# First loads, value columns and attention order of a decoder layer on eight cores

### What is the reference?

```python
def layer(x, ...):                       # D_MODEL 2048, A_WIDTH 1024, 4 heads of 512, N_MEM 256
    xn = rmsnorm(x, norm_mix_g)
    u, v, bg, cg, xin, ga, gb = jnp.split(xn @ w_in, IN_SPLITS, axis=-1)
    v = layernorm(v, ln_v_g, ln_v_b)
    ...                                  # spatial gate, short convolution, merge
    h = x + merged @ w_mix_out
    h = h + cross_attn(rmsnorm(h, norm_x_g), k_mem, v_mem, w_q, w_x_out)
    h = h + jnp.square(jax.nn.relu(rmsnorm(h, norm_mlp_g) @ w_up)) @ w_down

def cross_attn(hn, k, v, w_q, w_xo):     # per sequence: sample tokens each have their own k, v (a cache)
    q = (hn @ w_q).reshape(n, t, X_HEADS, X_HEAD_DIM)
    s = jnp.einsum("bthd,bmhd->bhtm", q, k) * (X_HEAD_DIM ** -0.5)
    p = jax.nn.softmax(s, axis=-1)
    o = jnp.einsum("bhtm,bmhd->bthd", p, v).reshape(n, t, D_MODEL)
    return o @ w_xo
```

### What was edited?

Three parts. (a) x is loaded ahead of the constants; the first two slab buffers are loaded in four quarters with 512 value columns, and the `x` units multiply the seven tiles by 512 columns; the `v` units have 256-column groups s = 1 and 2 left, and tiles 7 and 8 at 512. (b) The key and value ring moves from M to rbc, CA and S, so its loads may start after mix unit 0; head 0's queries are cut into a sample part (`qs`, `qse`) and a prompt part, and its `k` units stand among its `q` units. (c) The prompt scores come in four parts of two tiles in a single bank, among the `pv` and `xo` units; `tp` follows among the last `xo` units, and `q` units are halved (`qa`, `q`) with `vv` units between the halves.

```diff
 def pe_order():
     o = [("x", k) for k in range(KC)]
-    for s in range(4):
+    for s in range(3):
...
-    o += [("q0a",), ("st", 1, 15), ("q", 0, 0), ("q", 0, 1), ("q", 0, 2), ("q", 0, 3)]
-    o += [("sp", 0, 0), ("sp", 0, 1)] + [("k", 0, b) for b in range(16)]
+    o += [("qs",), ("st", 1, 15), ("qse",)]
+    for c in range(4):
+        o.append(("q", 0, c))
+        o += [("k", 0, b) for b in range((0, 7, 10, 13)[c], (7, 10, 13, 16)[c])]
+    o += [("sp", 0, p) for p in range(4)]
     for h in range(1, 4):
-        o += [("ss", h - 1), ("q", h, 0), ("tp", h - 1), ("ts", h - 1), ("q", h, 1)]
-        o += [("vv", h - 1, b) for b in range(5)] + [("q", h, 2)]
-        o += [("vv", h - 1, b) for b in range(5, 10)] + [("q", h, 3)]
-        o += [("vv", h - 1, b) for b in range(10, 16)]
-        o += [("pv", h - 1, c) for c in range(4)] + [("sp", h, 0), ("sp", h, 1)]
+        n_vv = (0, 2, 2, 2, 2, 2, 3, 3) if h > 1 else (0, 0, 0, 4, 3, 3, 3, 3)
+        o.append(("ss", h - 1))
+        for i in range(8):
+            o.append(("q" if i % 2 else "qa", h, i // 2))
+            if i == 0:
+                o.append(("ts", h - 1))
+            if h == 1 and i in (1, 2):
+                o.append(("tp", 0, i - 1))
+            o += [("vv", h - 1, b) for b in range(sum(n_vv[:i]), sum(n_vv[:i + 1]))]
+        o += [("pv", h - 1, 0), ("pv", h - 1, 1), ("sp", h, 0), ("pv", h - 1, 2), ("pv", h - 1, 3)]
         for k in range(KC):
             o += [("xo", h - 1, k), ("k", h, k)]
-    o += [("ss", 3), ("tp", 3)] + [("pv", 3, c) for c in range(4)]
+            if k in (3, 6, 9):
+                o.append(("sp", h, k // 3))
+            if k in (13, 15):
+                o.append(("tp", h, (k - 13) // 2))
+    o += [("ss", 3)] + [("pv", 3, c) for c in range(4)]
...
+        kvr = [t[:, c:c + 512].bitcast(BF16) for t, c in (
+            (rbc, 0), (rbc, 512), (CA, 0), (CA, 512), (CA, 1024), (S, 1156), (S, 1668))]
...
         def _(e):                                   # SyncE's queue
-            for dst, src in ((ident_f[:, :], ident[:, :]), (gn[:, :, :], gains[:, :, :]), ...):
-                e.dma_start(out=dst, in_=src).then_inc(const_in, 16)
+            e.dma_start(out=gn[:, :, :], in_=gains[:, :, :]).then_inc(gn_in, 16)
             for k in range(KC):
+                if k == 3:
+                    e.dma_start(out=ident_f[:, :], in_=ident[:, :]).then_inc(ident_in, 16)
...
         def _(e):                                   # GpSimd's queue
+            for i in range(4):
+                if i >= 2:
+                    e.wait_ge(dve_op, DVE["X", 3 * i - 5])
+                e.dma_start(out=wbuf[:, i // 2, (i % 2) * 2048:(i % 2) * 2048 + 2048],
+                            in_=W["w_vx"][i // 2, :, (i % 2) * 2048:(i % 2) * 2048 + 2048]).then_inc(v_in[i], 16)
+            e.wait_ge(dve_op, DVE["X", 8])
...
-                need = PE[kv_units[i - NKV]] if i >= NKV else PE["mix", 15]
+                need = PE[kv_units[i - NKV]] if i >= NKV else PE["mix", 0]
...
                 if kind == "x":
                     k = u[1]
-                    if k == 0:
-                        e.wait_ge(dve_op, DVE["c", 5])
-                    wb = slab(("v", 0))
+                    if k % 4 == 0:
+                        e.wait_ge(v_in[k // 4], 16)
+                    wb = wbuf[:, 0:2, :].rearrange("p a (k n) -> p (a k) n", n=512)
                     e.wait_ge(dve_op, DVE["X", k])
                     for ti in range(7):
-                        e.matmul(vb_of(0, ti)[:, 0:256], lhsT=X[:, k, ti * P:(ti + 1) * P], rhs=wb[:, k, :], ...
+                        e.matmul(vb_of(0, ti), lhsT=X[:, k, ti * P:(ti + 1) * P], rhs=wb[:, k, :], ...
...
+                elif kind in ("qs", "qse"):
+                    ws = [slab(("q", 0, i)) for i in range(2)]
+                    e.wait_ge(act_op, ACT["xn", 1, 14 if kind == "qs" else 15])
+                    for k in (range(15) if kind == "qs" else range(15, KC)):
+                        for c in range(4):
+                            m = e.matmul(mb[0][:, c * P:(c + 1) * P], lhsT=ws[c // 2][:, k, (c % 2) * P:(c % 2 + 1) * P],
+                                         rhs=X2[:, k, NPR:TO], ...
...
                 elif kind == "sp":
+                    if h == 0:
+                        if p == 2:
+                            e.wait_ge(act_op, ACT["rs", 1])
+                        else:
+                            take_set(u)
+                    else:
+                        e.wait_ge(act_op, ACT["ex", h, 2 * p - 1] if p else ACT["osc", h - 1])
+                    for t in (2 * p, 2 * p + 1):
+                        o = sp_bank(h, p)[:, (t % 2) * 256:(t % 2) * 256 + 256]
```

More of the change, by code:

```diff
@@ L81, in pe_order @@
             o.append(("st", 2, k - 2))
-            o += [("vv", 3, b) for b in range(16) if 2 + (b * 14) // 16 == k]
+        if k >= 1:
+            o.append(("vv", 3, k - 1))
+    o.append(("vv", 3, 15))
     o += [("xs", 0), ("xs", 1), ("st", 2, 14), ("st", 2, 15), ("sts", 2), ("up", 0, 0), ("rb", 2, 0), ("rb", 2, 1),
@@ L122, in act_order @@
     o.append(("rs", 1))
-    o += [("ex", 0, t) for t in range(8)] + [("stc", 0)]
+    o += [("stc", 0)] + [("ex", 0, t) for t in range(8)]
     for h in range(1, 4):
-        o += [("sex", h - 1), ("tpc", h - 1), ("tsc", h - 1), ("osc", h - 1), ("pvc", h - 1, 0), ("pvc", h - 1, 2)]
-        o += [("ex", h, t) for t in range(8)] + [("stc", h)]
-    o += [("sex", 3), ("tpc", 3), ("pvc", 3, 0), ("pvc", 3, 2), ("tsc", 3)]
+        o += [("sex", h - 1), ("tsc", h - 1)]
+        if h == 1:
+            o += [("tpc", 0, 0), ("tpc", 0, 1)]
+        o += [("osc", h - 1), ("pvc", h - 1, 0), ("pvc", h - 1, 2)]
+        o += [("ex", h, t) for t in range(8)] + [("tpc", h, 0), ("stc", h), ("tpc", h, 1)]
+    o += [("sex", 3), ("pvc", 3, 0), ("pvc", 3, 2), ("tsc", 3)]
     for k in range(KC):
@@ L139, in dve_order @@
 def dve_order():
-    o = [("c", i) for i in range(6)] + [("X", k) for k in range(KC)]
-    o += [("rc", 0), ("dg", 0), ("dgh",), ("rr",)]
+    o = [("c", i) for i in range(4)] + [("X", k) for k in range(KC)]
+    o += [("rc", 0), ("dg", 0), ("dgh",), ("c", 4), ("c", 5), ("rr",)]
     o += [("mn", q) for q in range(4)] + [("mrc",), ("mdg",)]
@@ L169, in dve_order @@
     o += [("r1", k) for k in range(KC)] + [("rc", 1)]
-    o += [("q", 0, c) for c in range(4)]
-    o += [("mx", 0, 0), ("nm", 0, 0), ("mx", 0, 1), ("nm", 0, 1), ("ri", 0), ("pn", 0)]
+    o += [("qs",)] + [("q", 0, c) for c in range(4)]
+    for p in range(4):
+        o += [("mx", 0, p), ("nm", 0, p)]
     for h in range(1, 4):
[L173 to L176, removed]
+        o += [("smx", h - 1), ("snm", h - 1)]
+        if h == 1:
+            o.append(("ri", 0))
+        o += [("sri", h - 1), ("spn", h - 1)]
+        if h == 1:
+            o.append(("pn", 0))
+        o += [("q", h, c) for c in range(4)]
+        o += [("pvc", h - 1, 1), ("mx", h, 0), ("nm", h, 0), ("pvc", h - 1, 3)]
+        for k in range(KC):
+            o.append(("xo", h - 1, k))
+            if k in (3, 6, 9):
+                o += [("mx", h, k // 3), ("nm", h, k // 3)]
+            if k == 11:
+                o += [("ri", h), ("pn", h)]
     o += [("smx", 3), ("snm", 3), ("sri", 3), ("spn", 3), ("pvc", 3, 1), ("pvc", 3, 3)]
@@ L189, in slab_order @@
 def slab_order():
-    o = [(("v", s), "w_vx", s, ("v", s, 8)) for s in range(4)]
+    o = [(("v", s), "w_vx", s, ("v", max(s - 1, 0), 8)) for s in range(4)]
     for n in CXBU:
@@ L236, in set_units @@
             o.append((u, "dve", ("r1", u[1])))
[L237 to L244, removed]
+        elif n == "qa" or (n == "q" and u[1] == 0):
+            o.append((("q", u[1], u[2]), "dve", ("q", u[1], u[2])))
+        elif n == "sp" and u[1] == 0 and u[2] != 2:
+            o.append((u, "act", ("ex", 0, 2 * u[2] + 1)))
         elif n == "pv":
@@ L294, in build_program, with slab_in, v_number, v_bank_reader @@
     slab_at = {s[0]: i for i, s in enumerate(slabs)}
+    def slab_in(i):
+        return 16 * (i // NB + (0 if i % NB < 2 else 1))
+    def v_number(s, ti):
+        return ti - 7 if s == 0 else 2 + 9 * (s - 1) + ti
+    def v_bank_reader(n):
+        if n < 6:
+            return ("vs", 0, n)
+        m = n - 6
+        return ("vs", 0, 7 + m) if m < 2 else ("vs", 1 + (m - 2) // 9, (m - 2) % 9)
     sets = set_units()
@@ L321, in build_program @@
         O = Mb[:, 4 * TO:8 * TO].rearrange("p (c t) -> p c t", c=4)
[L322 to L325, removed]
+        pn = Mb[:, 8 * TO:8 * TO + 2048].rearrange("p (t m) -> p t m", t=8)
+        expf = Mr[:, 5632:7680].rearrange("p (t m) -> p t m", t=8)
+        PT = Mb[:, 15360:15360 + 2 * TO].rearrange("p (a t) -> p a t", a=2)
+        expfs = Mr[:, 8832:9088]
         Zr = sb("Z", [P, 8 * TO])
@@ L395, in build_program @@
         const_in, lnv_in, mem_in = sem("const_in"), sem("lnv_in"), sem("mem_in")
+        gn_in, ident_in, wsp_in = sem("gn_in"), sem("ident_in"), sem("wsp_in")
```

(110 more changed lines are left out.)

78 lines of the change are left out of this document (40 added, 38 removed).

### What did one profiled run look like?

The page is one execution under the profiler, slowest core; times in us unless marked ns, Lnnn a source line. Parts: engine busy times, 40 slices in busy tenths (PEclk is TensorE's granted clock), DMA queues, the critical chain, the costliest instruction groups (busy, mean ns, idle before and its releaser), DMA issues.

```text
span 2412.5 us, 34907 instructions; the slowest of 8 cores (2394.2 to 2412.5 us)
## 1 busy us (share of the span) xinstructions
PE 2250.0 (93%) x15390; PEld 1394.4 (58%) x15390; DVE 640.5 (27%) x620; ACT 331.5 (14%) x520; POOL 146.3 (6%) x280
## 2 busy tenths in 40 slices
PE   3899999999999999679788899999999999999994
PEld 2766666666666666446454566666666666666662
DVE  1163433222233211114425511111111111111114
ACT  2530000000100122110101511001100110011110
POOL 0000000000000000112221000000000000000000
PEclk8899999999999999889999999999999999999997
DMA  8445455444454673967887433333333333333324
GB/s 191 124 80 102 82 104 99 85 79 90 75 100 84 132 182 63 143 106 123 136 138 129 75 70 70 70 63 64 68 70 70 70 70 66 63 66 70 71 53 157
DMA packets 50979, 226.32 MB, mean 94 GB/s; under 512 B 6032, under 2 KB 8592, under 8 KB 31760
## 3 DMA queue, kind: packets, MB, share of 16 engines
q0 software_dynamic: 39744, 188.76, 45.4%
q1 hardware_dynamic: 11088, 35.34, 4.6%
HBM read 400.63 MB, written 12.20 MB: 171 GB/s over the span
## 4 chain that ended last, share of the span: by engine, by line
PE 89%; DMA 5%; DVE 2%; ACT 1%; issue 1%; POOL 0%; SPq 0%; DVEq 0%; ACTq 0%; POOLq 0%
PE accA L497 41%; PE accB L497 40%; DMA Z<-xT 2%; DMA M<-cv 2%; PE accA L529 1%; PE mb L612 1%; PE mb L600 1%; PE accB L529 1%; DMA M<-ck 1%; DVE BIG L1259 1%; PE accA L736 1%; PE accB L736 1%; ACT S L900 0%; PE mb L504 0%; PE mb L671 0%
## 5 line engine op out<-in xcount | busy, mean ns | idle before, releaser
L497 PE MATMUL accB<-M,wbuf 128*128 128x384 bf16 x2208 | 372.4, 328 | 12.5 <-ACT S L900 10.5
L497 PE MATMUL accA<-M,wbuf 128*128 128x384 bf16 x2208 | 370.5, 327 | 6.2 <-ACT S L900 5.2
L497 PE MATMUL accA<-Z,wbuf 128*128 128x384 bf16 x1968 | 334.7, 331 | 1.5 <-DVE M L1185 1.5
L497 PE MATMUL accB<-BIG,wbuf 128*128 128x384 bf16 (+1 forms) x1920 | 324.2, 327 | 0.0
L497 PE MATMUL accA<-BIG,wbuf 128*128 128x384 bf16 (+1 forms) x1920 | 322.6, 326 | 1.2 <-ACT sts L878 1.2
L497 PE MATMUL accB<-Z,wbuf 128*128 128x384 bf16 x1872 | 311.8, 327 | 0.7 <-DVE M L1185 0.7
L497 PEld LDWEIGHTS accB<-M,wbuf 128*128 128x128 bf16 x2208 | 214.0, 98 | 153.1 <-issue 16.4
L497 PEld LDWEIGHTS accA<-M,wbuf 128*128 128x128 bf16 x2208 | 213.4, 98 | 145.4 <-issue 7.9
L497 PEld LDWEIGHTS accA<-Z,wbuf 128*128 128x128 bf16 x1968 | 194.6, 99 | 133.3 <-issue 10.3
L497 PEld LDWEIGHTS accB<-BIG,wbuf 128*128 128x128 bf16 x1920 | 187.9, 98 | 127.1 <-issue 1.7
L497 PEld LDWEIGHTS accA<-BIG,wbuf 128*128 128x128 bf16 x1920 | 187.5, 98 | 126.7 <-issue 1.4
(11 more groups left out here) (192 smaller groups left out, 1202.1 us busy)
## 6 DMA issues: line engine op xcount, KB each, us to landing
wbuf<-w_up POOLq DMA_DIRECT2D x32, 1024.0 KB, 8.2
wbuf<-w_down POOLq DMA_DIRECT2D x32, 1024.0 KB, 8.3
M<-ck POOLq DMA_DIRECT2D x64, 256.0 KB, 11.0
M<-cv POOLq DMA_DIRECT2D x64, 256.0 KB, 11.0
Z<-xT SPq DMA_DIRECT2D x16, 577.0 KB, 6.4
BIG<-xT SPq DMA_DIRECT2D x16, 576.0 KB, 30.8
y<-BIG SPq DMA_DIRECT2D x16, 576.0 KB, 5.4
wbuf<-w_cx POOLq DMA_DIRECT2D x8, 1024.0 KB, 9.6
```

Of the source, the lines that this page charges most:

```text
L497: m = e.matmul(a[:, t, 0:w], lhsT=wb[:, k0 + k, col:col + P], rhs=src[:, k0 + k, t * NW:t * NW + w], start=(k == 0), stop=(k == nk - 1))
```

### What were the times without the change?

| | before |
|---|---|
| time, median of 3 (us) | 2415.72 (2412.61 to 2415.98) |
| profiled execution: time / span of its slowest core (us) | 2414.05 / 2412.5 |
| spans of the eight cores (us) | 2394.2 to 2412.5 |
| busy PE / PEld / DVE / ACT (us) | 2250.0 / 1394.4 / 640.5 / 331.5 |
| chain that ended last, by engine | PE 89%, DMA 5%, DVE 2%, ACT 1% |
| DMA queue with the casts (software_dynamic) | 188.76 MB written, 45.4% of 16 engines |

### What was predicted before the run?

It took TensorE as the limit over the whole span, but DMA in the first 72 us and TensorE's waits in the attention; 24 (a), 14 (b) and 32 (c) sum to 70 us, giving 2346 us, range 2325 to 2372.

### Faster or slower?

The kernel now needs 3.1% less time.

The changed kernel takes 0.9689 of the time before (95% interval 0.9659 to 0.9719). The two executions that the ratio rests on took 2337.21 and 2342.07 us, against 2412.61 to 2415.98 us before. Two other executions (2595.39 and 2708.28 us) ran with the four cores of one die at a lower clock and are left out, as is one of the kernel before (2535.07 us), which is why a median over all four (2468.73 us) says nothing about the change. The profiled execution took 2337.21 us, its slowest core 2335.4 us; before, the slowest core of the profiled execution took 2412.5 us. The difference to be explained between the two traces is 77.1 us.

A forecast was written before the change was run, and what follows sets the result against it.

The forecast's parts named there:

- the three places: Start of the kernel, part (a), 24 us; head 0, part (b), 14 us; attention, part (c), 32 us.
- x ahead of the constants: First 72 us: x no longer queues behind constants and three full slabs; one slab fills unused 0.23 of DMA; 11 us.
- 512 columns in the x units: Value units: x units do twice the columns in spare TensorE time, so seven 256-column units leave the stretch; 13 us.
- Head 0's keys loaded during the mix stage, and its queries split: Head 0: 17.0 us of key waits and some 4 of low clock go, minus about 3 and 4 in costs; 14 us.
- the split queries: Head 0: a cost within part (b), splitting the queries takes about 3 us more.
- the four score parts: Head 0: a cost within part (b), four score parts with nothing between them take about 4 us.
- Scores among the output units: Attention: the 15.7 us of waits between scores and exponentials go, with some 6 us of low clock behind them.
- Values, half of 18.9 us: Attention: only half of the 18.9 us of value waits is taken back, as DMA loads limit a head.
- The last head's transposes out of the tail: End of the attention: the last head's transposes leave the tail; 4 us.
- Score parts hold up VectorE among the output units: Attention, xo units: score parts hold up VectorE there, a cost of minus 3 us.
- The forecast's own 81 us of loads in a head: Attention: at full share DMA moves 155 GB/s, so a head's 12.6 MB take 81 us, about TensorE's need.
- The way to the other side: Low-clock x units give back part (a), nine score parts each wait 5.2 us; near 2420 us; chance of slower 0.02.

### Why was the prediction right?

The main cause of the measured outcome: in the attention TensorE no longer stands waiting for keys, values and exponentials. From the start of head 0's queries to the first `up` unit the kernel before took 411.1 us and the kernel after 349.8, so 61.3 of the 77.1 us lie there; in the three whole heads between head 0 and the last output stage TensorE's idle time fell from 44.0 to 13.4 us and its busy time for the same products from 248.4 to 238.2 us, with the granted clock at 0.94 to 1.00 instead of 0.89 to 0.95. With the scores put back into one block alone these three heads took about 14 us longer, with the value products put back into bunches alone two of them 17.2 us, and with the first key loads held back alone head 0 took 11.8 us longer. Another 21.2 us come from the start, and 5.5 go back in the mix stage and the MLP.

The forecast was 2346 us, 70 less than before, within 2325 to 2372. The two executions took 2337 and 2342 us. The direction and the three places were right; the terms were these.

- *x ahead of the constants, 11 us.* Measured 6.4 us up to the first value unit (6.4 to 8.9 in the four traces that share this phase). The step that was mis-sized is "one slab moves behind most of x and fills the unused share of the DMA": that slab still came in the middle of x (one block took 13.2 us to land beside it, and TensorE stood 7.4 us). With the slab released only after the last block of x the value units began another 6.4 us earlier, and yet their stage ended 0.7 us later, since TensorE then waited 4.0 us for the slab and twice ran at a lower clock (3.1 us together). Up to its landing the DMA share was 0.90 in that kernel, 0.98 at the end, part of it for loads that were not wanted yet; so the bytes leave little room, but whether a better order gains something stays open.
- *512 columns in the x units, 13 us.* Measured 14.8 us in the value units. Seven units of 256 columns are gone, at 1.75 us each (as the later ones run) 12.2 us; the rest is that the first three units took 7.8 us before, at a low clock after the gaps in x, where three such units take 5.2 at full clock. This is read from the two traces; it was not tried alone.
- *Head 0's keys loaded during the mix stage, and its queries split, 14 us.* Measured 15.0 us in head 0. The size was right, the reason only in part: the ring has seven buffers, so only seven of the head's sixteen keys can load during the mix stage, and in the kernel before the first seven were not waited for at all; the 17.0 us were waits for the others. These went because the keys are now used among the query units, which gives the ring time to refill. With the first loads held back until the mix stage's end the seven were wanted too early: 10.1 us of waits, head 0 55.8 us instead of 44.0. Early loads without the new place were not run. The costs were put too high: the split queries take about as long as before (four times 6.9 us and 3.6 for the sample part, against four times 7.8; 3 us more forecast), the four score parts waited 2.0 us (4 forecast). Left out of the sum was that the seven loads delay a weight slab of the mix stage: 3.3 us of wait in that trace, 0.2 to 2.1 in three others, none with the loads held back.
- *Scores among the output units, 15.7 us of waits and 6 of clock.* All of the 15.7 us in heads 1 to 3 went. With the scores back in one block, still in four parts, the three heads took about 14 us longer together, with waits of at most 2.7 us instead of 5.2. So the forecast named the right wait, but two things share in ending it: exponentials start after two tiles instead of six, and output units fill the rest.
- *Values, half of 18.9 us.* 8.7 us of waits remain, so the half was right for the total, but by luck. The reason given was that the loads of a head take 81 us, as long as TensorE's work on it. They do: heads 2 and 3 took 80.8 and 80.7 us, at a DMA share of 0.98 to 1.00 and with TensorE busy for 97% of the time. But these heads wait 1.4 and 1.2 us only; 6.2 us are in head 1, where the products start late. What ends the waits is the even use of the ring: with the products back in three bunches, heads 2 and 3 took 8.8 and 8.4 us longer, the DMA share over the head fell from 0.98 to 0.86, and to 0.51 in the part that used no buffer.
- *The last head's transposes out of the tail, 4 us.* Measured 5.5 us in the last output stage: the wait of 2.6 us behind the transposes is one of 0.7, and the four `pv` units after it take 1.0 us each instead of 1.3 to 1.9. This too is read from the two traces alone.
- *Score parts hold up VectorE among the output units, minus 3 us.* That did not come: the waits for VectorE there were 1.9 us, against 3.0 before.

In the three heads the forecast came to 28.2 us (15.7, 6, 9.5, minus 3) and the traces give 40.8: idle time down by 30.6, of which 15.7 are exponentials and 10.2 values, and 4.7 smaller waits that the forecast did not count; busy time down by 10.2 instead of 6. That is the largest error of the sum, 12.6 us. The forecast's own 81 us of loads in a head would have given more: from 96.3 and 95.5 us down to 81 is 15 us in each of heads 2 and 3, and 15.5 and 14.8 were measured. The early end of x was wrong by 4.6 us the other way, and 5.5 us were lost in the mix stage and the MLP, for which the sum had nothing. So the total came out 7 us from the 77.1 measured in part by luck: its errors have different signs.

Not all is told apart by a run. In heads 2 and 3 the scores and the value products, each put back alone, give back 12.3 and 12.8 us of the 15.5 and 14.8; for the rest, and for the 512 columns, no run stands by itself.

The way to the other side (x units at the low clock, and nine score parts that wait 5.2 us each) did not happen. Some x units did run at the low clock, 3.2 us against 1.8, but between those TensorE waited for x in any case; and no score part in heads 1 to 3 waited for exponentials.

### What carries over to other kernels?

A ring of buffers loads only as steadily as it is used: where its consumer stops for longer than the ring is deep, the DMA idles and the time is lost later. Here 18 us without a use let the DMA share fall to 0.51, and heads that had taken 81 us took 89 to 90. Spreading the uses among other work mended that with the ring as it was; a deeper ring was not tried. Loading the ring early and spreading its uses go together: early loads fill it once, and only uses refill it. And where the DMA is near its limit, moving one load behind the others can just move the wait from one unit to another, as it did with the third weight slab. What took time out of the value units was more work per byte that has landed (512 columns per x tile instead of 256, 14.8 us with the clock).

### What did the runs show of the hardware?

TensorE and the DMA were both near their limit for 160 us without harm to either: at a DMA share of 0.98 to 1.00 TensorE's granted clock was 1.00, and an output unit of 12 matmuls took 2.11 us as it did at a share of 0.75 to 0.81 in the kernel before.

How a cast load counts, from a stretch of the kernel with the third weight slab held back, in which only uncast loads ran, the last block of x, mem and constants (columns: length, busy by engine, granted clock, DMA share, GB/s):

```profile
55.00:58.80 3.80, 3.23 (x18) 1.40 (x19) 1.25 (x2) 1.98 (x2) 0.00 (x0) 0.59 1.00 300
```

That is 300 GB/s at full share; the attention's loads moved 157 GB/s at a share of 1.00, about half of it. GB/s counts bytes as written, and the attention's loads are cast from four bytes to two. The profile's page of the changed kernel gives 400.63 MB read from HBM, which is twice the 189.06 MB written by the casting queue and 22.6 MB of uncast loads. So a cost by the bytes read (314 and 300 GB/s) fits both rates. It isn't told apart from the packets: 2.4 KB as written in the cast loads' and 6.2 KB in the uncast ones'. The Trainium skill, "DMA: Bandwidth & Descriptors", Specifications, gives a limit of about 358 GB/s of HBM per core. As an estimate from that page, loads that read two bytes for each one written would stop near 179 GB/s written; the 157 GB/s here lie under it.

A wait of a few microseconds can cost more than its length. After 10.1 us of short waits for keys a query unit took 9.50 instead of 7.07 us at a granted clock of 0.74, and after 2.59 us for exponentials an output unit took 3.37 instead of 2.11 at 0.60. It need not: the same wait of 2.02 us among the value units was followed by three units in 5.40 us in the changed kernel, at a granted clock of 1.00, and in 7.07 us in the kernel with the third slab held back, where the clock was 0.58 at first.
